# A gated two-block network on one Trainium2 core: a quarter of the u product moved behind the v products, and the last two gate rows packed

## The chip, the cores and the metric

The kernel is one program on one core of a Trainium2 chip. The time is the device time of the core in microseconds. The kernel before took 1697.69 us (median of three runs, 1696.17 to 1700.99).

Names: TensorE (PE) multiplies matrices into PSUM, ScalarE (ACT) evaluates functions, VectorE (DVE) does elementwise work, POOL (GpSimd) and SP issue DMAs. `G`, `M` and `T` are the PSUM tiles here, `ring` is a buffer of four slots in SBUF through which all weights pass.

## The reference

Two blocks over 256 tokens of 1024 features, everything in float32. The first block has two layers: an mLSTM mixer and, in layer 1, a spatial gating unit, each followed by a feed forward net. All mixers and nets have a norm in front and one behind, with scale, shift and gate rows made from a conditioning vector c. The change touches layer 1:

```python
mod = silu(c) @ ada_w[i] + ada_b[i]                  # 6 rows of 1024 for each layer
sh1, sc1, g1, sh2, sc2, g2 = split(mod, 6)
h = rmsnorm(x, norm_g[i, 0]) * (1 + sc1) + sh1
# i == 1: spatial gating
z = gelu(h @ b_w_in + b_b_in)                        # 1024 -> 4096
u, v = split(z, 2)                                   # 2048 each
v = layernorm(v, ln_g, ln_b)
sv = einsum('gts,bnsgc->bntgc', tril(ws), v) + bs    # chunks of 128 tokens, 16 groups
y = (u * sv) @ b_w_out                               # 2048 -> 1024
x = x + g1 * rmsnorm(y, norm_g[i, 1])
h = rmsnorm(x, norm_g[i, 2]) * (1 + sc2) + sh2
x = x + g2 * rmsnorm(square(relu(h @ ffn_w1[i])) @ ffn_w2[i], norm_g[i, 3])
```

The second block (attention over selected keys, a convolution, and a sum over picked expert rows) is not touched.

## The kernel before

**Units and halves.** The weights are cut into units (the table `UNITS`), each of two halves of 1 MB. The products of layer 1's gating are `b_u` (4 units, one for each 512 columns of u), `b_v` (4 units) and `b_out` (two output blocks `nb`, with four halves each). The rows of `mod` come from the `ada...` units: `ada1d` holds the scale and shift of the second norm pair, `ada1e` and `ada1g` the two halves of the row g2 of layer 1.

**High and low parts.** Most products run as three: the weights and the activations are each split into a high part (fp32r) and the rest. For each weight half of the units in `SPLIT`, ScalarE copies ring to `whi` (L608), VectorE subtracts to `wlo` (L1676), and TensorE multiplies hi by hi, hi by lo, lo by hi. `whi` and `wlo` have two places each, so ScalarE may split half q only when TensorE has used half q - 2 (`split_used`). VectorE's subtraction is what releases the ring slot (`raw_free`). The activations have such pairs too: `hTh`, `hTl`, and for the gated values `uhT` (L803, ScalarE) and `ulT` (L2149, VectorE, function `gated_low`, which signals `u_low`).

**The ring.** SP issues one DMA per half, in the order that `ring_order` writes down: the order of the units, with some halves moved forward (`AHEAD`). Slots go round: half number h takes slot h modulo 4 here, and SP waits until the half before in that slot has been released. SP does this in order, so a wait holds all that is behind it. A half of an unsplit unit is released by TensorE's products; the two halves of a column unit (`ada1d`, `ada1f` ...) are released together.

**Two forms of a mod row.** `modulation_columns` (L1053) packs the 128x128 array in four column groups of 32: 32 matmuls of 128 columns give 512 outputs, each group of 32 rows holding 128 of them. `pick_columns` on VectorE picks scales and shifts as columns, `gate_row` makes a row of gate (bias and gain applied), which POOL sends through memory and spreads over the partitions (`spread_row`). The other form, `modulation`, multiplies the whole array, 16 matmuls of 256 columns for each half, so that the row already stands on all partitions; VectorE adds it to a bias row and multiplies the gain in later (`gain_row`). `ada1e` and `ada1g` use the other form.

**The stage around the change,** in program order. TensorE: four units of b_u (L997), ws_sums(0), ada1f and b_v in turn (L1007), `modulation` of ada1e, then `mixed_tokens(0)`, ada1d(0), `mixed_tokens(1)`, ada1d(1), then b_out, `modulation` of ada1g, and norm(3) with the transposes (L1142), then up1. `mixed_tokens(r)` are the sv products of half r of the 16 groups, of token chunk 0 into `M` (L1327) and of chunk 1 into `T` (L1331). ScalarE: gelu of u (L786) and of v (L796), one Sqrt for the layer norm (L798), the copies to `uhT`, then `post`. VectorE: statistics of v (L2083), normalizing (L2113), `gate(t, r)` (eight instructions L2131, one product L2141), `gated_low`, `pick_columns` of ada1d(r) (L1737, L1744), the splits of b_out, `post(2)` and `norm(3)`. In `post` ScalarE squares y and takes the root (L683, L699), VectorE multiplies the row (L1853), takes the reciprocal (L1870) and adds to x (L1876); in `norm(3)` it scales an identity (L1799), by which the transposes multiply.

Of the kernel before, what the change touches and what calls it, by code (L numbers as in the profile page):

```python
# [12 lines left out]
P = 128  # L13
# [40 lines left out]
SPLIT = ("a_qk", "a_v", "a_o", "a_out", "up0", "down0", "b_u", "b_v", "b_out", "up1", "down1", "qi", "qkv", "glu",  # L54
# [7 lines left out]
BLOCKS = [(name, FEWER.get(name, n)) for name, n in UNITS]  # L62
# [13 lines left out]
def starts(table):  # L76
    out, at = {}, 0
    for name, n in table:
# [7 lines left out]
SPLIT0 = starts([(name, 2 * n * (name in SPLIT)) for name, n in UNITS])  # L86
ROWS = {"ada0b": 0, "ada0e": 2, "ada1c": 4, "ada1h": 5}
# [21 lines left out]
AHEAD = {("ada0e", 0): ("down0", 2), ("ada1c", 0): ("b_u", 1), ("ada1f", 0): ("b_v", 2), ("ada1e", 0): ("b_out", 2),  # L109
         ("ada1g", 0): ("up1", 1)}  # L110
# [10 lines left out]
def ring_order():  # L121

    order = [(name, j) for name, j, _ in OPENING]
    for name, n in UNITS:
# [21 lines left out]
PAIRED = [RAW[name, 2 * i] for name, n in UNITS if name in COLUMNS for i in range(n) if (name, 2 * i) in RAW]  # L146
FIRST = ("a_qk", "up0", "b_u", "up1", "qi")
RAW_OF = [RAW[name, i] for name, n in UNITS if name in SPLIT for i in range(2 * n)]
# [45 lines left out]
def slot_source(wpack, name, j):  # L194

    h0 = 2 * UNIT0[name]
# [22 lines left out]
def build(nc, A, out):  # L219
    with ExitStack() as ctx:  # L220
# [122 lines left out]
        rbias = carve(modf, 0, (6, P))  # L343
        rgain = carve(modf, 6 * P, (6, P))
# [12 lines left out]
        gain1 = carve(arena, 11264, (D,))  # L357
# [64 lines left out]
        row_dram = nc.dram_tensor("gate_rows", (6, 4 * P), F32, kind="Internal").ap()  # L422
# [78 lines left out]
        def _(pool):  # L501
# [20 lines left out]
            for u in range(6):  # L522
# [9 lines left out]
            pool.wait_ge(sem("columns0"), 1)  # L532
            load(mod_part(1, 5), A["ada_b"][1, 5 * D:].partition_broadcast(P), "l_mod1")

            def spread_row(u):
# [4 lines left out]
                part = mod_part(*((0, 2), (0, 5), (1, 2))[u // 2])[:, u % 2 * 512:(u % 2 + 1) * 512]  # L540
# [14 lines left out]
            load(gain1, A["norm_g"][1, 3].partition_broadcast(P), "l_gain")  # L555
            for u in (4, 5):
# [36 lines left out]
        def _(act):  # L593
# [82 lines left out]
            def post(name):  # L676
# [9 lines left out]
                for nb in range(2):  # L686
                    for j in range(2 * parts * nb + 2, min(2 * parts * (nb + 1) + 2, 4 * parts)):
# [94 lines left out]
            for u in range(4):  # L782
                split("b_u" if u < 3 else "b_v", (u + 1) % 4)
                b = block_done(act, "b_u", u)
# [199 lines left out]
        def _(pe):  # L984
# [33 lines left out]
            def modulation(b, half, w, xT):  # L1018

                return product(G[:, b % 2, 0, half * 256:(half + 1) * 256], lambda k: xT[:, k, :], lambda k: w[:, k, :])  # L1020

            def modulation_columns(name, units=None):

                for i in units or range(dict(UNITS)[name]):
# [52 lines left out]
            def simple(kind, xT, name, n=None, u0=0, ready=None):  # L1077
                for i in range(u0, u0 + (n or dict(UNITS)[name])):
# [262 lines left out]
            simple(modulation, cB, "ada1e")  # L1341
# [7 lines left out]
            simple(modulation, cB, "ada1g")  # L1349
# [292 lines left out]
        def _(dve):  # L1642
# [74 lines left out]
            def modulation(name, i):  # L1717
                l, first = ADA[name]
# [929 lines left out]
```

## Time and profile before

| what | value |
|---|---|
| runs before, median (lowest, highest) | 1697.69 us (1696.17, 1700.99) |
| profiled execution, its time | 1694.57 us |
| its span | 1692.8 us |
| TensorE busy | 1511.9 us, 89% |
| VectorE busy | 1053.5 us, 62% |
| ScalarE busy | 522.8 us, 31% |
| mean granted clock of TensorE | 0.989 |

Times in the tables of the trace are in microseconds from the start of the span. A row of a timeline gives the start, the length, the engine, the line and the operation, the tile written and the tiles read, the size and the number of instructions that it merges; in brackets stands the idle time before it and what ended it. A float32 matmul (not fp32r) is two passes and counts twice in such rows: 32 matmuls of L1053 stand as x64. The chain of waits names at each time the work that everything later hung on. The granted clock is 1.00 at 2.4 GHz and 0.50 at 1.2 GHz.

### The profile page before, as it was taken

How to read it: one execution, taken by the hardware profiler on the slowest of the kernel's cores; microseconds unless marked ns; L12 is line 12 of the kernel's file. 1: busy time of each engine (PE TensorE's matmuls, PEld its weight loads, DVE VectorE, ACT ScalarE, POOL GpSimd, SP SyncE). 2: the span in 40 equal slices, each digit the busy share in tenths (PEclk: the TensorE clock that was granted, in tenths of full speed). 3: DMA queues.
4: the chain of work that ended last, by engine and by line, in shares of the span. 5: the costliest groups of instructions: out<-in, count | busy, mean ns of one | idle time of the engine just before them, and what ended most of it. 6: DMA issues, size and time to landing. Idle time of an engine off the chain costs nothing.

```text
span 1692.8 us, 20453 instructions
## 1 busy us (share of the span) xinstructions
PE 1511.9 (89%) x8155; PEld 1060.9 (63%) x8155; DVE 1053.5 (62%) x1855; ACT 522.8 (31%) x724; POOL 518.3 (31%) x575
## 2 busy tenths in 40 slices
PE   5999999999999999999999997777777778987787
PEld 4977899879887999879777596322222223432234
DVE  3376655445485665454898579867676757665453
ACT  3444454334333444343412221211212121212111
POOL 3000000000000000000000045677777777777770
PEclk9999999999999999999999998799999999999999
DMA  9768556758665545554432469999999999999993
GB/s 360 261 231 309 220 189 211 246 201 314 257 238 191 182 174 191 183 196 150 151 125 87 174 251 420 417 418 417 418 418 418 418 418 419 418 418 418 419 418 133
DMA packets 115721, 486.53 MB, mean 287 GB/s; under 512 B 13192, under 2 KB 13376, under 8 KB 99248
## 3 DMA queue, kind: packets, MB, share of 16 engines
q0 software_dynamic: 78032, 281.88, 41.4%
q1 hardware_dynamic: 37600, 203.44, 33.2%
q8 instruction: 59, 0.97, 0.2%
q14 instruction: 30, 0.25, 0.0%
HBM read 484.18 MB, written 1.07 MB: 287 GB/s over the span
## 4 chain that ended last, share of the span: by engine, by line
PE 50%; DVE 15%; POOL 15%; DMA 12%; issue 6%; ACT 2%; SPq 0%; POOLq 0%; DVEq 0%; ACTq 0%
PE G L1007 21%; PE G L997 19%; POOL late L586 7%; POOL mod L586 3%; DMA mod<-in_peer_v,mod 3%; DMA ybuf<-in_peer_v,mod 2%; DMA ybuf<-in_peer_u,mod 2%; PE M L1586 2%; POOL arena L586 2%; POOL ybuf L586 2%; DVE late L2488 1%; DMA late<-in_wpack 1%; DVE wlo L1676 1%; DMA arena<-in_peer_v,mod 1%; DVE mod L2488 1%
## 5 line engine op out<-in xcount | busy, mean ns | idle before, releaser
L1676 DVE TENSOR_TENSOR wlo<-ring,whi 128x2048 fp32r<-128x2048 f32 x120 | 275.0, 2292 | 273.5 <-ACT whi L608 273.1
L608 ACT ACTIVATE whi<-ring 128x2048 fp32r<-128x2048 f32 x120 | 229.4, 1912 | 358.4 <-PE G L1007 197.7
L1586 PE MATMUL M<-late,cB 128*128 128x512 f32 x480 | 233.6, 614 | 48.6 <-DMA late<-in_peer_v,mod 48.6
L2488 DVE SCALAR_TENSOR_TENSOR late<-late,G 128x1024 f32<-128x1024 f32 x128 | 154.0, 1219 | 90.5 <-DMA late<-in_peer_u,mod 90.5
L1586 PEld LDWEIGHTS M<-late,cB 128*128 128x128 f32 x480 | 83.0, 189 | 197.0 <-DMA late<-in_peer_v,mod 131.2
L932 ACT ACTIVATE cB<-consts,mod 128x128 f32<-128x128 f32 x240 | 90.2, 398 | 361.4 <-PE M L1586 357.8
L1586 PE MATMUL M<-mod,cB 128*128 128x512 f32 x240 | 119.3, 624 | 31.6 <-DMA mod<-in_peer_v,mod 29.1
L586 POOL DMA_INDIRECT late<-in_peer_u,mod x128 | 121.8, 952 | 42.0 <-issue 36.3
L586 POOL DMA_INDIRECT late<-in_peer_v,mod x128 | 121.3, 947 | 39.1 <-issue 33.3
L1586 PEld LDWEIGHTS M<-mod,cB 128*128 128x128 f32 x240 | 42.1, 192 | 106.1 <-DMA mod<-in_peer_v,mod 69.9
L997 PE MATMUL G<-hTh,wlo 128*128 128x256 f32 x760 | 108.2, 286 | 0.0
L997 PE MATMUL G<-hTl,whi 128*128 128x256 f32 x760 | 108.1, 286 | 0.0
L997 PE MATMUL G<-hTh,whi 128*128 128x256 f32 x760 | 107.1, 284 | 0.0
L503 POOL DMA_DIRECT2D mod<-in_wkiwi x1 | 0.5, 527 | 341.3 <-DVE xs L1876 341.3
L997 PEld LDWEIGHTS G<-hTh,wlo 128*128 128x128 f32 x760 | 99.6, 195 | 0.0
L997 PEld LDWEIGHTS G<-hTl,whi 128*128 128x128 f32 x760 | 99.3, 194 | 0.0
L997 PEld LDWEIGHTS G<-hTh,whi 128*128 128x128 f32 x760 | 98.3, 192 | 0.1
L2488 DVE SCALAR_TENSOR_TENSOR mod<-mod,G 128x1024 f32<-128x1024 f32 x64 | 76.2, 1218 | 26.5 <-DMA mod<-in_peer_u,mod 26.1
L1007 PE MATMUL G<-whi,fl 128*128 128x512 f32 x320 | 87.7, 395 | 2.2 <-DVE wlo L1676 1.3
L1007 PE MATMUL G<-whi,fh 128*128 128x512 f32 x320 | 87.7, 395 | 1.1 <-ACT mod L709 1.1
L538 POOL DMA_DIRECT2D gate_rows<-mod x6 | 3.5, 578 | 249.5 <-DVE mod L1787 249.5
L586 POOL DMA_INDIRECT mod<-in_peer_u,mod x64 | 60.1, 939 | 46.2 <-DVE mod L2488 17.9
(421 smaller groups left out, 2494.9 us busy)
## 6 DMA issues: line engine op xcount, KB each, us to landing
ring<-in_wpack SPq DMA_DIRECT2D x182, 1024.0 KB, 5.3
mod<-in_wpack SPq DMA_DIRECT2D x6, 1024.0 KB, 8.0
late<-in_wpack SPq DMA_DIRECT2D x4, 1024.0 KB, 20.7
late<-in_peer_u,mod POOLq DMA_INDIRECT x128, 11.7
late<-in_peer_v,mod POOLq DMA_INDIRECT x128, 11.7
mod<-gate_rows POOLq DMA_DIRECT2D x6, 256.0 KB, 5.7
xs<-in_x SPq DMA_DIRECT2D x1, 1024.0 KB, 12.9
arena<-in_wsT POOLq DMA_DIRECT2D x1, 1024.0 KB, 10.5
```

The costliest lines, as they stand in the source:

```text
L503: pool.dma_start(dst, src).then_inc(sem(name), 16)
L538: pool.dma_start(row_dram[u].rearrange("(j n) -> j n", j=4), rbias[0:P:32, u, :]).then_inc(sem("row_out"), 16)
L586: nc.gpsimd.indirect_dma_start(out=rowbufs[j].rearrange("p a n -> p (a n)"), out_offset=None, in_=(A["peer_u"], A["peer_v"])[kind], in_off ...
L608: nc.scalar.activation(whi[:, q % 2, :], ring[:, SLOT[raw], :], ACT.Copy).then_inc(hi_done, 1)
L932: nc.scalar.activation(diags[:, k % DIAGS, :], ident, ACT.Copy, scale=actv[:, t, n:n + 1]).then_inc(sem("diag_made"), 1)
L997: ins = nc.tensor.matmul(dst, lhs(k), rhs(k), start=(first and k == 0), stop=(last and k == DC - 1))
L1007: ins = nc.tensor.matmul(dst, lhs(t, k0 + k), w[:, :, k, :], start=(first and n + k == 0), stop=(last and n == 2 and k == 3))
L1586: ins = nc.tensor.matmul(M[:, nb, :], diags[:, k % DIAGS, :], rowbufs[g % GBUF][:, nb, :], start=(n == 0), stop=(n == NSEL - 1))
L1676: V.tensor_tensor(wlo[:, q % 2, :], ring[:, SLOT[raw], :], whi[:, q % 2, :].bitcast(F32), ALU.subtract).then_inc(raw_free[SLOT[raw]], 1)
L2488: V.scalar_tensor_tensor(out=row, in0=row, scalar=1.0, in1=G[:, t, :, :], op0=ALU.mult, op1=ALU.mult, accum_out=dots[:, t, n:n + 1]).then_ ...
```

## The change

Three things are changed.

1. The unit order `RUN`: b_u has three units, and its fourth quarter of columns becomes a unit `b_w` behind b_v (same weights, same split products, same gelu, later). It stands where `modulation` of ada1e stood.
2. ada1e and ada1g are computed by `modulation_columns` and `gate_row`, POOL spreads them (rows 6 and 7 of `gate_rows`), and both stand between b_out and norm(3), with three warm matmuls between. `modulation`, `modulations`, `gain_row` and their two loads of whole rows are gone. VectorE makes the first gate row in front of norm3's columns and the second behind them.
3. The splits of b_out are placed anew on ScalarE and VectorE, and the halves ahead in the ring: b_out(0,0) and (0,1) are loaded in front of ada1d.

```diff
+LAST_U = 3
+RUN = [unit for name, n in UNITS if name not in ("ada1e", "ada1g")
+       for unit in {"b_u": [("b_u", LAST_U)], "b_v": [("b_v", 4), ("b_w", 1)],
+                    "b_out": [("b_out", 4), ("ada1e", 1), ("ada1g", 1)]}.get(name, [(name, n)])]
...
-ROWS = {"ada0b": 0, "ada0e": 2, "ada1c": 4, "ada1h": 5}
+ROWS = {"ada0b": 0, "ada0e": 2, "ada1c": 4, "ada1h": 5, "ada1e": 6, "ada1g": 7}
...
-AHEAD = {("ada0e", 0): ("down0", 2), ("ada1c", 0): ("b_u", 1), ("ada1f", 0): ("b_v", 2), ("ada1e", 0): ("b_out", 2),
-         ("ada1g", 0): ("up1", 1)}
+AHEAD = {("ada0e", 0): ("down0", 2), ("ada1c", 0): ("b_u", 1), ("ada1f", 0): ("b_v", 2), ("ada1d", 0): ("b_out", 2),
+         ("ada1e", 0): ("up1", 1)}
...
-            pool.wait_ge(sem("columns0"), 1)
-            load(mod_part(1, 5), A["ada_b"][1, 5 * D:].partition_broadcast(P), "l_mod1")
...
-            load(gain1, A["norm_g"][1, 3].partition_broadcast(P), "l_gain")
-            for u in (4, 5):
+            for u in range(4, 8):
                 spread_row(u)
...
+            for u in range(LAST_U):
+                split(*(("b_u", u + 1) if u + 1 < LAST_U else ("b_v", 0)))
+                u_gelu(u)
             for nb in range(4):
-                if nb < 3:
-                    split("b_v", nb + 1)
-                else:
-                    split("b_out", 0)
+                split(*(("b_v", nb + 1) if nb < 3 else ("b_w", 0)))
                 read_out(act, "b_v", nb)
...
             nc.scalar.activation(lnstd, mv[:, :, 1], ACT.Sqrt, bias=epsc).then_inc(sem("ln_std"), 1)
+            split_one("b_out", 0, 0)
+            u_gelu(LAST_U)
             for r in range(2):
                 for t in range(TT):
+                    if r == 1:
+                        split_one("b_out", t, 1 - t)
...
-            post("b_out")
+            post("b_out", 3)
...
             simple(wide, hT, "b_v", 2, 2)
-            simple(modulation, cB, "ada1e")
+            simple(rows, hT, "b_w")
             mixed_tokens(0)
...
-            simple(modulation, cB, "ada1g")
+            modulation_columns("ada1e")
+            warm(M[:, 0, :], 3)
+            modulation_columns("ada1g")
             norm(3)
...
+                if n == 3:
+                    gate_row("ada1e", 0)
                 if n < 5:
                     x_parts(f"norm{n}", evac, n)
                     split_one(FIRST[n], 0, 1)
...
                     elif n == 3:
-                        modulations("ada1g")
+                        gate_row("ada1g", 0)
...
-            split_one("b_out", 0, 1)
+            split_one("b_w", 0, 1)
             statistics(3)
...
-            modulations("ada1e")
-            for i in range(4):
-                read_out(dve, "b_u", i)
+            split_one("b_out", 0, 0)
...
             for r in range(2):
                 for t in range(TT):
                     gate(t, r)
+                if r == 1:
+                    long_lows("b_out", 2, 3)
                 for t in range(TT):
                     gated_low(t, r)
                 pick_columns("ada1d", r)
+                if r == 0:
+                    split_one("b_out", 0, 1)
             bias_columns("ada1d")
-            long_lows("b_out", 2, 4)
+            long_lows("b_out", 3, 4)
             scale_column(1, 1)
             long_lows("b_out", 4, 6)
             y_rows(2, 0)
             long_lows("b_out", 6, 8)
             post(2)
             norm(3)
-            gain_row()
```

The order of VectorE's instructions from the first gate of r = 0 to the first gate of r = 1, in the kernel before. L2131 and L2141 are `gate`, L2149 is `gated_low`, L1737 and L1744 are the pick of ada1d(0).

```order
265 L2131 SCALAR_TENSOR_TENSOR arena<-T,mod 128x128 x3
266 L2131 SCALAR_TENSOR_TENSOR arena<-T,mod 128x128 [waits t_ready]
267 L2131 SCALAR_TENSOR_TENSOR arena<-T,mod 128x128 x3
268 L2141 TENSOR_TENSOR arena<-arena 128x8x128 [waits t_free0,t_free1]
269 L2149 TENSOR_TENSOR fh<-arena,fl 128x1024 [waits u_high,gated]
270 L2149 TENSOR_TENSOR fh<-arena,fl 128x1024 [waits u_high]
271 L1737 TENSOR_TENSOR mod<-G,mod 128x128 [waits raw_free1]
272 L1744 TENSOR_REDUCE small<-mod 128x4 [waits g_free1]
273 L2131 SCALAR_TENSOR_TENSOR arena<-M,mod 128x128 [waits m_ready,dve_step]
```

The same place in the changed kernel (line numbers of that kernel):

```order
265 L2116 SCALAR_TENSOR_TENSOR arena<-T,mod 128x128 x3
266 L2116 SCALAR_TENSOR_TENSOR arena<-T,mod 128x128 [waits t_ready]
267 L2116 SCALAR_TENSOR_TENSOR arena<-T,mod 128x128 x3
268 L2128 TENSOR_TENSOR arena<-arena 128x8x128 [waits g_free0,g_free1,t_free0,t_free1]
269 L2136 TENSOR_TENSOR fh<-arena,fl 128x1024 [waits u_high,gated]
270 L2136 TENSOR_TENSOR fh<-arena,fl 128x1024 [waits u_high]
271 L1730 TENSOR_TENSOR mod<-G,mod 128x128 [waits raw_free3]
272 L1737 TENSOR_REDUCE small<-mod 128x4 [waits g_free0]
273 L1682 TENSOR_TENSOR wlo<-ring,whi 128x2048 [waits hi_done,dve_step]
274 L2116 SCALAR_TENSOR_TENSOR arena<-M,mod 128x128 [waits m_ready]
```

Row 273 is the low part of b_out(0,1). It stood ahead of the layer norm's last statistics; now it stands between the two halves of the gating.

SP's DMAs from ada1d on, in the changed kernel; rows 103 to 106 are the four halves of ada1d (slots 2, 3, 0, 1), rows 107 and 108 are b_out(1,0) and (1,1):

```order
101 L492 DMA ring<-in_wpack 128x2x1024 [waits raw_free0]
102 L492 DMA ring<-in_wpack 128x2x1024 [waits raw_free1]
103 L492 DMA ring<-in_wpack 128x2048 [waits raw_free2]
104 L492 DMA ring<-in_wpack 128x2048 [waits raw_free3]
105 L492 DMA ring<-in_wpack 128x2048 [waits raw_free0]
106 L492 DMA ring<-in_wpack 128x2048 [waits raw_free1]
107 L492 DMA ring<-in_wpack 128x2x1024 [waits raw_free3,raw_free2]
108 L492 DMA ring<-in_wpack 128x2x1024 [waits raw_free3]
```

Rows 101 and 102 load b_out(0,0) and (0,1) into slots 0 and 1, and rows 105 and 106, ada1d(1), wait for those two halves to be split. In the kernel before, slots 0 and 1 behind b_out were taken by ada1d(0), and ada1d(1) took slots 2 and 3 behind ada1e:

```order
101 L486 DMA ring<-in_wpack 128x2x1024 [waits raw_free0]
102 L486 DMA ring<-in_wpack 128x2x1024 [waits raw_free1]
103 L486 DMA ring<-in_wpack 128x2048 [waits raw_free2]
104 L486 DMA ring<-in_wpack 128x2048 [waits raw_free3]
105 L486 DMA ring<-in_wpack 128x2048 [waits raw_free0]
106 L486 DMA ring<-in_wpack 128x2048 [waits raw_free1]
107 L486 DMA ring<-in_wpack 128x2048 [waits raw_free2]
108 L486 DMA ring<-in_wpack 128x2048 [waits raw_free3]
```

There rows 103 and 104 are ada1e, 105 to 108 are ada1d.

TensorE behind the last sv products, in the changed kernel (L1335 is `mixed_tokens(1)`, L1057 is ada1d(1), L1015 is b_out(0,0)):

```order
565 L1335 MATMUL T<-arena 128x128 [waits t_free0]
566 L1335 MATMUL T<-arena 128x128 x3
567 L1057 MATMUL G<-ring,cB 32x128 [waits raw_full1,raw_full0,g_free1]
568 L1057 MATMUL G<-ring,cB 32x128 x31
569 L1015 MATMUL G<-whi,fl 128x512 [waits u_low,raw_free0,g_free0]
```

The order of these is that of the kernel before; what is waited for is now slots 0 and 1.

## Rows read from the trace of the kernel before

**Rows 1.** The page: busy time, and shares of the chain of waits.

```profile
PE 1511.9 (89%) x8155; PEld 1060.9 (63%) x8155; DVE 1053.5 (62%) x1855; ACT 522.8 (31%) x724; POOL 518.3 (31%) x575
...
PE 50%; DVE 15%; POOL 15%; DMA 12%; issue 6%; ACT 2%; SPq 0%; POOLq 0%; DVEq 0%; ACTq 0%
```

**Rows 2.** Chain of waits, 374 to 600 us: start, length, what.

```profile
390.86 43.21 PE G L997 x360
...
478.03 2.29 DVE wlo L1676
...
519.69 33.86 PE G L1007 x144
553.55 6.91 PE G L997 x32
560.46 0.91 PE T L1142 x8
```

**Rows 3.** Timeline of PE, 374 to 600 us.

```profile
486.70 7.07 PE L997 MATMUL G<-ring,cB 128*128 128x256 f32 x32
494.70 2.02 PE L1327 MATMUL M<-arena 128*128 128x128 f32 x16 [0.93 <-DVE arena L2113]
...
504.11 1.95 PE L1053 MATMUL G<-ring,cB 128*32 128x128 f32 x64
...
547.79 1.10 PE L1007 MATMUL G<-whi,fl 128*128 128x512 f32 x4
...
553.39 7.07 PE L997 MATMUL G<-ring,cB 128*128 128x256 f32 x32
```

**Rows 4.** Timeline of DVE, 374 to 600 us.

```profile
484.75 2.29 DVE L1676 TENSOR_TENSOR wlo<-ring,whi 128x2048 fp32r<-128x2048 f32 x1
...
497.35 2.16 DVE L2131 SCALAR_TENSOR_TENSOR arena<-M,mod 128x128 f32<-128x128 f32 x8
...
506.93 0.29 DVE L1744 TENSOR_REDUCE small<-mod 128x4 f32<-128x128 f32 x1
...
514.23 2.36 DVE L2149 TENSOR_TENSOR fh<-arena,fl 128x1024 fp32r<-128x1024 f32 x2
...
550.00 2.29 DVE L1676 TENSOR_TENSOR wlo<-ring,whi 128x2048 fp32r<-128x2048 f32 x1 [3.31 <-ACT whi L608]
...
555.04 0.17 DVE L1870 RECIPROCAL small<-small 128x1 f32<-128x1 f32 x1
...
559.66 0.29 DVE L1799 TENSOR_SCALAR mod<-consts,small 128x128 f32<-128x128 f32 x1
```

**Rows 5.** Timeline of ACT, 374 to 600 us.

```profile
401.53 1.28 ACT L786 ACT_TABLE_LOAD   x1
...
412.94 1.55 ACT L786 ACTIVATE arena<-G,small 128x256 f32<-128x256 f32 x4
...
458.17 1.92 ACT L608 ACTIVATE whi<-ring 128x2048 fp32r<-128x2048 f32 x1 [5.39 <-DMA ring<-in_wpack]
...
554.37 0.29 ACT L699 ACTIVATE small<-small 128x1 f32<-128x1 f32 x1
```

**Rows 6.** SP's loads of the ring, 430 to 570 us: time to landing.

```profile
DMA to landing us min/median/max: 4.7/5.0/11.0
```

**Rows 7.** Timeline of SP, 450 to 455 us.

```profile
451.83 3.27 SPq L486 DMA_DIRECT2D ring<-in_wpack  x4
```

**Rows 8.** Timeline of PE, 10 to 60 us.

```profile
18.10 3.21 PE L1053 MATMUL G<-ring,cB 128*32 128x128 f32 x64 [3.12 <-DMA ring<-in_wpack]
...
22.93 1.98 PE L1147 MATMUL M<-consts 128*128 128x512 f32 x4
...
50.41 3.64 PE L1186 MATMUL M<-wgate,hT 128*128 128x16 f32 x32
```

**Rows 9.** Stretch of 3 us: busy time of each engine, granted clock, DMA.

```profile
core 0: us, PE busy (x) PEld busy (x) DVE busy (x) ACT busy (x) POOL busy (x), PEclk, DMA share, GB/s
55.00:58.00 3.00, 3.00 (x16) 3.00 (x16) 0.35 (x3) 2.90 (x5) 0.00 (x0) 0.50 1.01 423
```

More of the change, by code:

```diff
@@ L51 @@
          ("glu", 2), ("qkv", 3), ("gates", 4), ("att", 1), ("conv", 1), ("out", 2), ("peer_q", 4), ("ple", 2)]
-SPLIT = ("a_qk", "a_v", "a_o", "a_out", "up0", "down0", "b_u", "b_v", "b_out", "up1", "down1", "qi", "qkv", "glu",
+LAST_U = 3
+RUN = [unit for name, n in UNITS if name not in ("ada1e", "ada1g")
+       for unit in {"b_u": [("b_u", LAST_U)], "b_v": [("b_v", 4), ("b_w", 1)],
+                    "b_out": [("b_out", 4), ("ada1e", 1), ("ada1g", 1)]}.get(name, [(name, n)])]
+SPLIT = ("a_qk", "a_v", "a_o", "a_out", "up0", "down0", "b_u", "b_v", "b_w", "b_out", "up1", "down1", "qi", "qkv", "glu",
          "out")
@@ L123, in ring_order @@
     order = [(name, j) for name, j, _ in OPENING]
-    for name, n in UNITS:
+    for name, n in RUN:
         for i in range(n):
@@ L194, in slot_source @@
 def slot_source(wpack, name, j):
+    if name == "b_w":
+        name, j = "b_u", 2 * LAST_U + j
     h0 = 2 * UNIT0[name]
@@ L521, in _ @@
             load(bif[:, :], A["b_if"].partition_broadcast(P), "l_bif")
-            for u in range(6):
+            for u in range(8):
                 i, n = u // 2, u % 2 * 512
@@ L674, in norm, with post @@
                 split_one(FIRST[n], 0, 1)
-            def post(name):
+            def post(name, done=2):
                 p, parts = POSTS.index(name), LONG.get(name, 0)
@@ L686, in post @@
                 for nb in range(2):
-                    for j in range(2 * parts * nb + 2, min(2 * parts * (nb + 1) + 2, 4 * parts)):
+                    for j in range(max(done, 2 * parts * nb + 2), min(2 * parts * (nb + 1) + 2, 4 * parts)):
                         split_one(name, j // 2, j % 2)
@@ L781, in _, with u_gelu @@
             act.wait_ge(sem("l_small"), 112)
-            for u in range(4):
-                split("b_u" if u < 3 else "b_v", (u + 1) % 4)
-                b = block_done(act, "b_u", u)
+            def u_gelu(u):
+                b = block_done(act, *(("b_u", u) if u < LAST_U else ("b_w", 0)))
                 for c in range(4):
@@ L1016, in rows @@
                 return ins
-            def modulation(b, half, w, xT):
-                return product(G[:, b % 2, 0, half * 256:(half + 1) * 256], lambda k: xT[:, k, :], lambda k: w[:, k, :])
             def modulation_columns(name, units=None):
-                for i in units or range(dict(UNITS)[name]):
+                for i in units or range(dict(RUN)[name]):
                     b, part, _ = place(name, i)
@@ L1077, in simple @@
             def simple(kind, xT, name, n=None, u0=0, ready=None):
-                for i in range(u0, u0 + (n or dict(UNITS)[name])):
+                for i in range(u0, u0 + (n or dict(RUN)[name])):
                     b = BLOCK0[name] + i
@@ L1715, in turned_in @@
                     ins.then_inc(t_free[n % 2], 1)
-            def modulation(name, i):
-                l, first = ADA[name]
-                dve.wait_ge(sem("l_mod1"), 16)
-                b, at = block_done(dve, name, i), first + i
-                part = mod_part(l, at // 2)[:, at % 2 * 512:(at % 2 + 1) * 512]
-                block_read(V.tensor_tensor(part, part, G[:, b % 2, 0, :], ALU.add), name, i)
-                read_out(dve, name, i)
-            def modulations(name):
-                for i in range(dict(UNITS)[name]):
-                    modulation(name, i)
             def pick_columns(name, i):
@@ L1774, in gate_row @@
                 if u == 0:
-                    dve.wait_ge(sem("l_rows"), 192)
+                    dve.wait_ge(sem("l_rows"), 256)
                 b = block_done(dve, name, i)
@@ L2062, in _ @@
             V.tensor_tensor(wsT, wsT, bcast(upper, 1, GG), ALU.mult).then_inc(sem("ws_masked"), 1)
-            for u in (1, 2, 3):
+            for u in range(1, LAST_U):
                 split("b_u", u)
@@ L2090, in _ @@
                 else:
-                    split_one("b_out", 0, 0)
+                    split_one("b_w", 0, 0)
                 b = block_done(dve, "b_v", nb)
@@ L2139, in gate @@
                         dve.wait_ge(t_free[n % 2], n // 2 + 1)
+                for i in (2 * r, 2 * r + 1):
+                    read_out(dve, *(("b_u", i) if i < LAST_U else ("b_w", 0)))
                 u = uT[:, 8 * r:8 * r + 8, t * P:(t + 1) * P]
```

25 lines of the change are left out of this document (9 added, 16 removed).

## The prediction, written before the result was known

> **What bounds the kernel now.** I read the page's busy shares first, then the chain of waits, then the engines' own timelines between 376 and 570 us, the stage that the change touches, and last the DMA landings and the granted clock. TensorE is busy 89% of the span [rows 1]. In this stage the chain of waits runs on TensorE in long pieces: 43.21 us of u products without a gap, and after the gating 33.86 us of b_out [rows 2]. Between them, from 478.03, it leaves TensorE for VectorE and comes back only at 519.69, when the weight half b_out(1,0) has its low part [rows 2]. Two stretches of the old `modulation` (32 matmuls, 7.07 us each, 6.91 to the next row) stand in waits: the one at 486.70 covers the statistics of the layer norm, and TensorE still idles 0.93 us behind it; the one at 553.39 covers the chain post, norm3 [rows 2, 3]. So the gating stage is bound by VectorE, from 484.75 to 519.6, and the rest by TensorE.
>
> **A u quarter as cover instead of the modulation.** Four quarters of u stay four; 96 matmuls of 43.21/360 us are 11.52 us each [rows 2]. Up to the end of the v products everything comes 11.52 us earlier. The new unit b_w cannot start before its first half's low part, which stands in VectorE's order where b_out(0,0)'s stood: end 484.75 + 2.29 = 487.04, less 11.52 = 475.52 [rows 4]. TensorE runs b_w from 475.56 to 487.08. The statistics and the four normalizing instructions, gate start 497.35 in the trace less 11.52 = 485.8, lie wholly beside it. Group sums and the sv products then start at 487.08; 16 passes take 2.02 us [rows 3], so the first gate starts at 489.13 against 497.35: 8.22 us won. The gelu of b_w (1.55 us for four instructions, and a table load of 1.28 [rows 5]) sits on ScalarE while that engine has nothing to copy: its first copy waits for the first gate, 3.4 us after b_w's end.
>
> **What the gates then wait for.** r = 0 takes VectorE from 497.35 to 507.22, 9.87 us [rows 4], so it ends at 499.00. Now the order matters. The split of b_out(0,1), which stood in front of the gates, now stands behind this pick of the columns: it ends at 499.03 + 2.29 = 501.32, the length as in [rows 4]. That instruction releases ring slot 1, and slot 1 is where the second half of `ada1d`(1) is to land. Before, this load went into a slot that the old ada1e had freed, and TensorE did not wait for it (the row at 504.11 has no idle time [rows 3]). TensorE needs it in front of all of b_out, since the products of ada1d(1) stand there in its order. It arrives there at 487.08 + (504.11 - 494.70) = 496.49 [rows 3]. The load is issued at 501.36. Landings in this stretch took 4.7 us at least, 5.0 in the median and 11.0 at most [rows 6]; the one issued at 451.83 as the first of several in a row was awaited until 458.17, 6.3 us [rows 5, 7]. This load too is followed at once by b_out(1,0) and b_out(1,1), which queue behind it on SP, so I take the row nearest in kind, 6.3: 507.66. The bounds are 506.1 and, with 11.0, 512.4. TensorE stands idle for 11.2 us (9.6 to 15.9).
>
> The clock: the trace has one place where TensorE did next to nothing before it fell, 3.64 us of 16-column matmuls at 50.41, and the granted clock read 0.50 (1.2 GHz) from 55 to 58 us although the engine was busy again [rows 8, 9]. The same 64 passes of a column group take 1.95 us at 1.00 and 3.21 us at the low level, right after an idle time of 3.12 [rows 3, 8]. Here it has nothing at all to do for over 9 us, so I take 3.2 for ada1d(1), with 1.95 as the other end. The Trainium skill, "TensorE: Matmul & The Clock Gate", Part 1 ("The HAM clock gate"), says that the half clock is the default state and activity releases it, and that a pause puts the engine back. It speaks against this change. By it the sum is the one taken here; if the clock held, the sum would be 1.3 us less.
>
> From there the steps are in line, because ScalarE may split b_out(1,0) only when TensorE has used b_out(0,0):
> - ada1d(1) 507.66 to 510.9;
> - first half step of b_out, 553.39 - 547.79 = 5.60 us [rows 3], to 516.5;
> - ScalarE's high part 1.92 [rows 5], VectorE's low part 2.29, the two gated lows 2.36 [rows 4], and some 0.1 of hand-overs between them: 6.7, to 523.2. TensorE's second half step, 5.60, lies beside this.
>
> Before, this point was 519.69 [rows 2]. So 3.5 us later in place of 8.2 earlier; the bounds are 0.6 (landing 4.7, full clock: 506.1 + 1.9 + 5.6 + 6.7 = 520.3) and 8.2 (landing 11.0). From here b_out takes its 33.86 us as before [rows 2]: the next half, b_out(1,1), can be split from the end of the second half step, is ready 4.3 us later, and is wanted 6.7 later.
>
> **The end of the stage.** The two packed gate rows cost 1.95 each, as ada1d [rows 3], the three warm matmuls 3/2 of the two at 22.93 [rows 8] = 3.0: 6.9 in all, beside the chain post, norm3. That chain, from 553.55 to the second scaled identity at 559.66 + 0.29, was 6.40 long and hidden behind 6.91 [rows 2, 4]. One thing is added to it. ScalarE's last table is now that of gelu, so the first Sqrt of this post needs a load, and the order shows it behind the wait for the square. It is 1.28 us [rows 5]; the Sqrt would end at 554.37 + 0.29 + 1.28 = 555.94, and VectorE's reciprocal stood at 555.04 [rows 4, 5], so the chain grows by 0.93 to 7.37 with the hand-over. That is 0.46 more than 6.91: the 13.8 us of modulation are gone from TensorE and nothing comes of it here. If the table load hid itself, 0.47 less than 6.91 would be left; both ends are kept. The cover holds if the last load, ada1g's second half, lands: it is issued when up1(0,0) has its low part, 1.3 us before the end of b_out, lands 3.4 to 5.0 after it [rows 4 to 6], and 1.95 on top is under 7.37.
>
> The Trainium skill, "ScalarE: Activation LUTs", "What ACT_TABLE_LOAD costs", adds a drain of about 1.38 us to the load of 1.28, 2.66 for a switch. The row at 401.53 is a load between two instructions with 1.28 and no drain to be seen; the row decides. By the page's figure this edit would cost 1.38 us more.
>
> **Costed at nothing.** The first product and sum of a gate row on VectorE (0.6 us) falls into the time in which VectorE waits for norm3's transposes (559.95 to 561.4, [rows 2, 4]: they start at 560.46 and take 0.9); the second, and the 1.9 us saved by the old row sums and gain, lie under up1, where TensorE is gapless. POOL's four more small row loads are issued in the opening, long before VectorE reads the first gate row. Two broadcast loads of 0.5 MB go; the chain of waits stays on TensorE where they ran, so 0, and not below, since nothing on the chain waited for them. The two new spreads land while up1 runs, and their reader is the last post, behind up1 and down1.
>
> **Sum.** +3.5 + 0.5 = +4.0 us; bounds +0.1 (0.6, and -0.5 with a hidden table load) and +8.7. The profiled execution took 1694.57 us (span 1692.8), so 1698.6; the median of the runs before is 1697.69, 3.1 above it, and I forecast a median: 1697.69 + 4.0 = 1701.7. The measurement tells about 0.3%, 5.1 us, from no change, so this is "no change" with a lean to slower.
>
> **Rivals.**
> 1. *The ring does not hold TensorE* (the load comes in time, or is not the one I think). Then b_out goes on when VectorE is through: 489.13 + (516.59 - 497.35) [rows 4] + two splits of 2.29 = 512.95, against 519.69: -6.7, and with +0.5 -6.3 us, 1691.4. For it: all the rows of durations. Against it: slot 1 and the orders of SP, VectorE and TensorE shown with the change, which leave no other way. 12 in 100.
> 2. *The clock stays down after the idle time.* If TensorE is still at 1.2 GHz through the first half step of b_out, 5.60 us become 9.2 (the column group's ratio 3.21/1.95 = 1.65 gives +3.6), and all of it is on the line above: +7.6, 1705.3, slower. It decides from some 1.1 us of low clock beyond ada1d(1). For it: three busy microseconds at 0.50 [rows 9]. Against: the 3.2 us of ada1d(1) are themselves busy. 18 in 100.
> 3. *Forecast*, +1 to +5: 70 in 100.
>
> From these: faster 0.12, slower 0.20 (rival 2, and the forecast's upper edge), the rest 0.68. The range leaves out rival 1 and the upper end of rival 2: 1692.5 to 1706.5; the forecast's own is 1698.5 to 1703.
>
> **What would show it.** The next trace should have: TensorE idle for about 11 us in front of ada1d(1)'s products, released by a ring DMA; the split of b_out(0,1) ending 5 to 6 us before that; a second, shorter idle (1.1 us) before b_out's third half step; granted clock 0.50 somewhere at 507 to 511; first gate near 489; b_out ending near 557; an ACT_TABLE_LOAD of 1.28 us in the last post of this stage and 7.4 us from b_out's end to norm3's transposes. I am wrong if that idle time is missing, if b_out ends before 553, or if the clock stays at 1.00.

## The result, and the profile after

| | before | changed kernel |
|---|---|---|
| median of 17 runs each | 1696.22 us | 1701.11 us |
| lowest, highest | 1694.16, 1700.99 | 1698.72, 1704.14 |
| ratio, 95% interval | | 1.0025 [1.0018, 1.0032] |
| profiled execution: time, span | 1694.57, 1692.8 | 1698.72, 1696.9 |

The changed kernel is 4.2 us slower by the ratio (0.0025 x 1696.2), with all of the interval above 1; the ratio lies inside the 0.3% that was named as the bound of "no change", and the upper end of its interval just outside. The forecast was 1701.7 and +4.0. It started from a median of three runs, 1697.69; from the median of 17 the same +4.0 would have given 1700.2.

The page of the changed kernel has nearly the same shares as [rows 1]:

```profile
PE 1507.6 (89%) x8225; PEld 1055.4 (62%) x8225; DVE 1052.1 (62%) x1856; ACT 525.3 (31%) x726; POOL 522.0 (31%) x581
```

TensorE is busy 4.3 us less, and the kernel takes 4.2 us more: so its idle time in the span has grown by 8.4 us (180.9 to 189.3). The chain of waits cannot be compared with [rows 2], because in this trace it can be followed back only to 967 us, behind this stage. So the stage is read from TensorE's timeline. Columns: start, length in us, engine, line, operation, output<-input, tile, count, idle time before it with what ended it.

```profile
380.61 2.05 PE L1146 MATMUL T<-mod,xs 128*128 128x128 f32 x16 [0.67 <-DVE mod L1785]
...
473.95 1.19 PE L1005 MATMUL G<-hTh,whi 128*128 128x256 f32 x8 [0.32 <-DVE wlo L1682]
...
485.54 1.95 PE L1331 MATMUL M<-arena 128*128 128x128 f32 x16
...
504.68 3.64 PE L1057 MATMUL G<-ring,cB 128*32 128x128 f32 x64 [9.76 <-DMA ring<-in_wpack]
508.25 1.78 PE L1015 MATMUL G<-whi,fl 128*128 128x512 f32 x4
...
521.53 1.16 PE L1015 MATMUL G<-whi,fl 128*128 128x512 f32 x4 [1.22 <-DVE fh L2136]
...
555.16 1.96 PE L1057 MATMUL G<-ring,cB 128*32 128x128 f32 x64
...
562.71 2.05 PE L1146 MATMUL T<-mod,xs 128*128 128x128 f32 x16 [0.94 <-DVE mod L1785]
```

From the top: norm2's first transposes; the start of b_w, the u quarter that moved; the group sums that the first gate waits for; ada1d(1) behind 9.76 us of nothing, released by a ring DMA, where the kernel before had no idle time [rows 3]; the first half step of b_out; its third half step behind 1.22 us for VectorE; the first packed gate row; and norm3's first transposes. The 64 passes of ada1d(1) take 3.64 us here, and the same 64 at 555.16 take 1.96.

VectorE, to be laid beside [rows 4]:

```profile
487.52 2.16 DVE L2116 SCALAR_TENSOR_TENSOR arena<-M,mod 128x128 f32<-128x128 f32 x8 [1.84 <-PE M L1331]
...
497.08 0.29 DVE L1737 TENSOR_REDUCE small<-mod 128x4 f32<-128x128 f32 x1
...
497.45 2.29 DVE L1682 TENSOR_TENSOR wlo<-ring,whi 128x2048 fp32r<-128x2048 f32 x1
499.65 2.15 DVE L2116 SCALAR_TENSOR_TENSOR arena<-M,mod 128x128 f32<-128x128 f32 x8
...
516.82 2.29 DVE L1682 TENSOR_TENSOR wlo<-ring,whi 128x2048 fp32r<-128x2048 f32 x1 [10.24 <-ACT whi L610]
519.03 2.36 DVE L2136 TENSOR_TENSOR fh<-arena,fl 128x1024 fp32r<-128x1024 f32 x2
...
557.75 0.16 DVE L1857 RECIPROCAL small<-small 128x1 f32<-128x1 f32 x1 [1.07 <-ACT small L701]
```

The gates start at 487.52 and not at 497.35, and the split of b_out(0,1) stands behind the pick of the columns, at 497.45. Then VectorE, which bounded this stage, stands idle for 10.24 us: it is TensorE now that is late, and with it ScalarE's high part of b_out(1,0) that releases the instruction at 516.82. The SP queue (499 to 502 us), the landings of the ring's loads between 430 and 570 us, and the granted clock (columns of the last view: stretch, its length, busy time and count of each engine, granted clock, DMA share, GB/s):

```profile
499.76 1.34 SPq L492 DMA_DIRECT2D ring<-in_wpack  x3
```

```profile
DMA to landing us min/median/max: 4.8/5.0/10.4
```

```profile
core 0: us, PE busy (x) PEld busy (x) DVE busy (x) ACT busy (x) POOL busy (x), PEclk, DMA share, GB/s
498.00:500.00 2.00, 0.00 (x0) 0.00 (x0) 2.00 (x3) 0.00 (x0) 0.00 (x0) 0.83 0.00 0
500.00:508.00 8.00, 3.32 (x64) 3.22 (x64) 6.42 (x17) 1.06 (x1) 0.00 (x0) 0.50 0.90 347
508.00:510.00 2.00, 2.00 (x13) 1.48 (x6) 0.00 (x0) 0.00 (x0) 0.00 (x0) 0.61 0.74 221
510.00:520.00 10.00, 10.00 (x45) 7.95 (x43) 3.18 (x2) 2.87 (x2) 0.00 (x0) 1.00 0.50 203
...
55.00:58.00 3.00, 3.00 (x28) 3.00 (x27) 0.35 (x2) 2.79 (x5) 0.00 (x0) 1.00 1.00 416
```

SP issues three loads back to back from 499.76, as soon as the split has ended (497.45 + 2.29). The DMA engines, with nothing to move between 498 and 500, start only then. Asked one by one, the three loads landed 4.8, 6.9 and 9.0 us after their issue. The granted clock is 0.50 (1.2 GHz) from 500 to 508, which is inside the idle time and through ada1d(1), and back at 1.00 after 510.

**How single traces are compared here.** The last row of that view is the same stretch as [rows 9]: the clock was 0.50 there in the trace of before and 1.00 in this one, and no instruction of it is touched by the change. Norm2's transposes start at 382.34 in the one and at 380.61 in the other. Such dips move the whole rest of a trace, so times of two traces are compared from norm2's first transposes, A (380.61 above), to b_out's third half step, S (521.53), and to norm3's first transposes, T (562.71):

| kernel | A | A to S | S to T | A to T | against before | ratio of times [95%] |
|---|---|---|---|---|---|---|
| before | 382.34 | 137.35 | 40.61 | 177.96 | | |
| changed | 380.61 | 140.92 | 41.18 | 182.10 | +4.14 | 1.0025 [1.0018, 1.0032] |
| e1_ring | 380.85 | 134.28 | 41.19 | 175.47 | -2.49 | 0.9988 [0.9978, 0.9999] |
| e2_split | 382.27 | 132.94 | 41.18 | 174.12 | -3.84 | 0.9976 [0.9967, 0.9985] |
| e3_warm | 384.06 | 138.72 | 41.18 | 179.90 | +1.94 | 1.0011 [1.0001, 1.0021] |
| e4_table | 380.88 | 140.85 | 40.17 | 181.02 | +3.06 | 1.0023 [1.0013, 1.0032] |
| e5_behind | 382.74 | 133.42 | 41.17 | 174.59 | -3.37 | 0.9992 [0.9983, 1.0001] |
| e6_packed | 382.87 | 138.36 | 40.33 | 178.69 | +0.73 | 0.9996 [0.9987, 1.0005] |
| e7_all | 385.25 | 130.71 | 40.17 | 170.88 | -7.08 | 0.9958 [0.9945, 0.9972] |
| e8_split_table | 382.69 | 132.93 | 40.17 | 173.10 | -4.86 | 0.9963 [0.9950, 0.9977] |

A alone lies anywhere between 380.61 and 385.25, with no product, split or read-out changed ahead of it; S to T repeats to 0.02 us among the kernels that have that part in common. So the whole loss lies in this stage: +4.14 us in the traces, 3.57 of it in front of S and 0.57 behind, against 4.2 us in the times.

### The profile page after: what moved, and what is told of

Its sections match the earlier page's. It is cut to its first block and busy times, and to the rows that moved or that the text cites. A ratio compares the mean times of both kernels' runs of the same rounds, so it can differ in the third digit from the quotient of the medians.

```text
span 1696.9 us, 20602 instructions
## 1 busy us (share of the span) xinstructions
PE 1507.6 (89%) x8225; PEld 1055.4 (62%) x8225; DVE 1052.1 (62%) x1856; ACT 525.3 (31%) x726; POOL 522.0 (31%) x581
## 5 line engine op out<-in xcount | busy, mean ns | idle before, releaser
L1015 PE MATMUL G<-whi,fl 128*128 128x512 f32 x320 | 88.3, 397 | 1.2 <-DVE fh L2136 1.2
L1015 PE MATMUL G<-whi,fh 128*128 128x512 f32 x320 | 87.6, 395 | 1.1 <-ACT mod L711 1.1
L1592 PE MATMUL M<-arena,cB 128*128 128x512 f32 x120 | 59.1, 615 | 15.6 <-DMA arena<-in_peer_v,mod 15.6
```

Of the source, the lines that this page charges most:

```text
L1015: ins = nc.tensor.matmul(dst, lhs(t, k0 + k), w[:, :, k, :], start=(first and n + k == 0), stop=(last and n == 2 and k == 3))
L1592: ins = nc.tensor.matmul(M[:, nb, :], diags[:, k % DIAGS, :], rowbufs[g % GBUF][:, nb, :], start=(n == 0), stop=(n == NSEL - 1))
```

## The experiments

The theory: the load of ada1d(1)'s second half goes into the slot that the late split of b_out(0,1) releases, TensorE waits for it and comes back at half clock, and that eats all that the earlier gates brought. The rivals: the time goes to something else in the gating (VectorE's or ScalarE's new order), to the clock alone, or to the packed gate rows and the missing cover.

**e1_ring: the ring's order undone.** ada1d(0) goes ahead of b_out(0,0) and (0,1) in the ring, ada1d(1) behind them as in the changed kernel, so that ada1d(1) goes behind ada1d(0) in slots 0 and 1, which TensorE frees itself, and no longer behind the split of b_out(0,1).

```diff
-AHEAD = {("ada0e", 0): ("down0", 2), ("ada1c", 0): ("b_u", 1), ("ada1f", 0): ("b_v", 2), ("ada1d", 0): ("b_out", 2),
+AHEAD = {("ada0e", 0): ("down0", 2), ("ada1c", 0): ("b_u", 1), ("ada1f", 0): ("b_v", 2), ("ada1d", 1): ("b_out", 2),
```

> The changed kernel with one line altered: b_out(0,0) and (0,1) are loaded behind ada1d(0) instead of in front of it, so ada1d(1) goes into slots that TensorE frees itself; the order on TensorE, VectorE and ScalarE stays. Theory (the ring holds TensorE through the late split of b_out(0,1)): ada1d(1) lands near 498 instead of 504.6, TensorE idles 3 us or less in front of it, the third half step of b_out starts near 512.2 instead of 521.5, and the kernel is 9 us faster than the changed one and 5 us faster than the kernel before (ratio to before near 0.997). Rival (VectorE's longer row of work between the gates is what costs, the load only hides beside it): the third half step stays within 2 us of 521.5 and the ratio to before stays above 1.001.

Measured: 0.9988 [0.9978, 0.9999], 1694.93 us, 6.2 us faster than the changed kernel by the medians. TensorE's timeline:

```profile
498.96 3.56 PE L1057 MATMUL G<-ring,cB 128*32 128x128 f32 x64 [3.82 <-DMA ring<-in_wpack]
502.45 1.21 PE L1015 MATMUL G<-whi,fl 128*128 128x512 f32 x4
...
515.13 1.17 PE L1015 MATMUL G<-whi,fl 128*128 128x512 f32 x4 [1.26 <-DVE fh L2136]
```

The wait falls from 9.76 to 3.82 us, and A to S from 140.92 to 134.28. The edit only reorders loads, so the ring is what the changed kernel waits for. But S was expected near 512.2 and came at 515.13, and the gain on before is 2.5 us where 5 had been expected: a load still comes 3.8 us late, and even behind that short wait the 64 passes take 3.56 us in place of 1.95. The load is ada1d(1)'s second half. TensorE frees its slot with ada1d(0) at 491.4, SP issues it at 491.88 as the second of three in a row, and it landed 6.9 us later, at 498.8.

**e2_split: the split in front of the gates.** The order in the ring stays; ScalarE and VectorE split b_out(0,1) ahead of the first gate.

```diff
             u_gelu(LAST_U)
+            split_one("b_out", 0, 1)
...
-                    if r == 1:
-                        split_one("b_out", t, 1 - t)
+                    if (r, t) == (1, 1):
+                        split_one("b_out", 1, 0)
...
             split_one("b_out", 0, 0)
+            split_one("b_out", 0, 1)
...
                 pick_columns("ada1d", r)
-                if r == 0:
-                    split_one("b_out", 0, 1)
```

> The changed kernel with the split of b_out(0,1) moved in front of the gates on ScalarE and VectorE, the ring order as it is. Theory: ada1d(1) lands near 496.5, before TensorE has need of it; the gates start 3.9 us later because the low part waits for b_w's gelu, the third half step of b_out starts near 513.2, 8.4 us faster than the changed kernel and 4 faster than before (ratio near 0.9975). Rival (VectorE's work is the cost): the same work in another place gives the same end, within 2 us of the changed kernel.

Measured: 0.9976 [0.9967, 0.9985], 1693.66 us.

```profile
495.17 2.05 PE L1332 MATMUL M<-arena 128*128 128x128 f32 x16 [2.40 <-DVE arena L2118]
...
499.71 1.95 PE L1058 MATMUL G<-ring,cB 128*32 128x128 f32 x64
...
515.21 1.16 PE L1016 MATMUL G<-whi,fl 128*128 128x512 f32 x4 [1.26 <-DVE fh L2138]
```

```profile
492.96 2.15 DVE L2118 SCALAR_TENSOR_TENSOR arena<-M,mod 128x128 f32<-128x128 f32 x8
...
510.50 2.29 DVE L1683 TENSOR_TENSOR wlo<-ring,whi 128x2048 fp32r<-128x2048 f32 x1 [0.72 <-ACT whi L610]
```

No wait for the ring is left, ada1d(1) is at full clock (1.95), and A to S is 132.94. The place of one split, on ScalarE and VectorE, decides over 8.0 us of the stage. Rival 1 of the prediction, that the ring does not hold TensorE, put S at 512.95 with A at 382.34, which is 130.6 us apart and has both splits of 2.29 behind the first gate. Here the first gate starts at 492.96, 3.90 us later behind A than rival 1 had it, because the split in front of it waits for the gelu of b_w on ScalarE. One split fewer stands behind the gate (-2.29), and VectorE waits 0.72 us for ScalarE's copy of b_out(1,0). That makes 132.9, and 132.94 was measured.

**e3_warm: work in the idle time.** The wait stays; nine warm matmuls on constants keep TensorE busy during it.

```diff
             mixed_tokens(1)
+            b = BLOCK0["ada1d"] + 1
+            block_free(b)
+            warm(G[:, b % 2, 1, :], 9)
             modulation_columns("ada1d", (1,))
```

> The changed kernel with nine warm matmuls (about 8.4 us) in TensorE's idle time in front of ada1d(1); nothing else moves. Theory (the clock falls in this idle time and costs 1.7 us in ada1d(1) and 0.7 in the first group of b_out): granted clock 1.00 through the stage, ada1d(1) in 1.95 us, 2.3 us faster than the changed kernel, ratio to before near 1.001. Rival (the low clock beside a wait costs nothing, since other engines set the pace): no difference to the changed kernel, 1.0025.

Measured: 1.0011 [1.0001, 1.0021], 1699.61 us.

```profile
498.23 7.89 PE L1151 MATMUL G<-consts 128*128 128x512 f32 x18
508.21 1.95 PE L1057 MATMUL G<-ring,cB 128*32 128x128 f32 x64 [2.09 <-DMA ring<-in_wpack]
...
522.78 1.16 PE L1015 MATMUL G<-whi,fl 128*128 128x512 f32 x4 [1.22 <-DVE fh L2139]
```

ada1d(1) starts as late as before, 124.15 us behind A against 124.07. From there to S it takes 14.57 us in place of 16.85, with the granted clock at 1.00 in every stretch from 496 to 512. So the low clock costs 2.28 us. The clock alone as the cause falls: without its cost the kernel is still 1.9 us slower than before, with the gates 8 us earlier.

**e4_table: the table load taken off the post's chain.** One more Sqrt, whose result nobody reads, stands on ScalarE in front of the post of b_out, where the engine is idle.

```diff
+            nc.scalar.activation(lnstd, mv[:, :, 1], ACT.Sqrt, bias=epsc)
             post("b_out", 3)
```

> The changed kernel with one more Sqrt on ScalarE directly behind the last copy of the gated values, so that the table is loaded there and not in the post. Theory: no table load behind b_out, the scaled identity 0.9 us earlier, transposes 6.6 us behind b_out's end instead of 7.5, 0.9 us faster than the changed kernel. Rival (a switch costs 2.66 us as the notes have it, drain included): 2 us or more faster.

Measured: 1.0023 [1.0013, 1.0032], 1701.13 us against 1701.11 for the changed kernel (from another set of runs). The time alone can't tell an effect of a microsecond. The traces can. ScalarE in the post, first in the changed kernel, then in this one:

```profile
555.26 0.60 ACT L685 ACTIVATE mod<-G 128x512 f32<-128x512 f32 x1 [3.60 <-PE G L1015]
555.76 0.19 ACT L685 ACTIVATION_READ_ACCUMULATOR mod<-G 128x1 f32 x1
556.03 1.28 ACT L701 ACT_TABLE_LOAD   x1
557.33 0.29 ACT L701 ACTIVATE small<-small 128x1 f32<-128x1 f32 x1
```

```profile
555.96 0.20 ACT L685 ACTIVATION_READ_ACCUMULATOR mod<-G 128x1 f32 x1
556.25 0.29 ACT L701 ACTIVATE small<-small 128x1 f32<-128x1 f32 x1
```

S to T goes from 41.18 to 40.17, and it is 40.17 again in e7_all and e8_split_table, the other two kernels without this load, while the four that have it and change only what lies in front of it show 41.17 to 41.19. The load costs 1.01 us. Without it TensorE has no idle time left in front of the transposes: the packed rows and warm matmuls then set the end of the stage.

**e5_behind: the waiting product moved behind work that needs no load.** ada1d(1)'s passes stand behind b_out's first half step; the late load itself stays.

```diff
+                    if (name, nb, s) == ("b_out", 0, 0):
+                        modulation_columns("ada1d", (1,))
...
             mixed_tokens(1)
-            modulation_columns("ada1d", (1,))
```

> The changed kernel with ada1d(1)'s products moved behind b_out's first half step on TensorE; ring order, splits and everything else stay, so its load still lands near 504.6. Theory (the late load costs because b_out stands behind it in TensorE's order): b_out starts at 497.4 when VectorE has picked ada1d(0), ada1d(1) runs at 504.7 to 506.6, the third half step starts near 512.2 instead of 521.5; 9.3 us faster than the changed kernel, ratio to before near 0.997. Rival (the late load itself or the split between the gates is the cost, wherever the products stand): within 2 us of the changed kernel.

Measured: 0.9992 [0.9983, 1.0001], 1694.64 us. TensorE, SP and ScalarE:

```profile
499.22 1.19 PE L1015 MATMUL G<-whi,fl 128*128 128x512 f32 x4 [2.18 <-DVE mod L1731]
...
506.97 1.95 PE L1057 MATMUL G<-ring,cB 128*32 128x128 f32 x64 [1.89 <-DMA ring<-in_wpack]
...
516.16 1.17 PE L1015 MATMUL G<-whi,fl 128*128 128x512 f32 x4 [1.47 <-DVE fh L2137]
```

```profile
501.88 1.33 SPq L492 DMA_DIRECT2D ring<-in_wpack  x3
```

```profile
509.43 1.92 ACT L610 ACTIVATE whi<-ring 128x2048 fp32r<-128x2048 f32 x1 [3.16 <-DMA ring<-in_wpack]
```

9.76 us of idle time become 2.18 and 1.89, and the clock holds. A to T is 7.5 us shorter than in the changed kernel, where 9.3 had been expected. ScalarE shows what was missed: it waits 3.16 us for b_out(1,0). That load is the second of the three at 501.88, behind ada1d(1)'s on SP, though its own slot was free before; it landed 7.1 us after its issue. The ratio gives 1.4 us on before where the traces give 3.4; the interval reaches 2.9, so the two don't quite meet, and half a microsecond of it is open. Both say faster than the changed kernel by more than 5 us, so the rival (within 2 us of it) falls.

**e6_packed: only the packed gate rows, no moved u quarter.** `LAST_U` is 4, b_w is gone, the splits stand as before; the two packed rows, their spreads and the warm matmuls stay.

```diff
-LAST_U = 3
+LAST_U = 4
-       for unit in {"b_u": [("b_u", LAST_U)], "b_v": [("b_v", 4), ("b_w", 1)],
+       for unit in {"b_u": [("b_u", LAST_U)],
```

> The kernel before with the packed gate rows behind b_out alone: u keeps its four units in front of v, there is no b_w, the splits stand as before. Theory: TensorE idles some 7 us beside the layer norm's statistics, but this stage hangs on VectorE, which loses 0.6 us of row sum; behind b_out the chain is 6.44 long in place of 6.91 (no table load, since ScalarE does no gelu there): 1.1 us faster than before, up to 0.5 slower if the clock falls in the idle time and the sv products run at 1.2 GHz. Rival (the old modulation was needed as cover, and its place left empty costs): 3 us or more slower than before.

Measured: 0.9996 [0.9987, 1.0005], 1696.69 us, the same as before.

```profile
495.25 3.63 PE L1327 MATMUL M<-arena 128*128 128x128 f32 x16 [7.83 <-DVE arena L2095]
...
521.23 1.19 PE L1011 MATMUL G<-whi,fl 128*128 128x512 f32 x4 [1.30 <-DVE wlo L1677]
```

Without anything in the old `modulation`'s place TensorE idles 7.83 us in front of the group sums and does these 16 passes slowly (3.63 in place of 2.02), and A to S is 1.0 longer than before; S to T is 0.28 shorter. Expected were 1.1 us faster to 0.5 slower. The traces say 0.7 slower, and the ratio says 0.7 faster with an interval from 2.2 faster to 0.8 slower, so the rival, 3 us or more slower, falls. So the two rows of 7.07 us were cover and little else: taking them away is worth nothing, and putting a u quarter in the first one's place is worth something only if whoever waits next comes earlier too.

**e7_all: e1_ring, e4_table and e5_behind together.** The rival to "they add up" was that e1_ring and e5_behind take away the same wait, so that this kernel would be at most 1 us better than e5_behind.

> The changed kernel with three edits at once: b_out's first halves loaded behind ada1d(0), ada1d(1)'s products behind b_out's first half step, and the early Sqrt. Theory: no ring wait at all, b_out from 497.4 without a gap but for ada1d(1), the third half step near 511.3, transposes 6.6 behind b_out's end; 11 us faster than the changed kernel and 7 faster than before, ratio near 0.996. Rival (the parts do not add up, since VectorE's row of work ends at 511 in all of them): no more than 1 us faster than the one with the products behind alone.

Measured: 0.9958 [0.9945, 0.9972], 1690.04 us (5 runs): 7.1 us faster than before, 11 faster than the changed kernel.

```profile
501.74 1.20 PE L1016 MATMUL G<-whi,fl 128*128 128x512 f32 x4 [2.18 <-DVE mod L1732]
...
507.52 1.96 PE L1058 MATMUL G<-ring,cB 128*32 128x128 f32 x64
...
515.96 1.16 PE L1016 MATMUL G<-whi,fl 128*128 128x512 f32 x4 [0.70 <-DVE fh L2138]
...
556.13 2.05 PE L1149 MATMUL T<-mod,xs 128*128 128x128 f32 x16
```

No ring DMA ends an idle time here. A to S is 130.71, and the prediction's rival 1 had 130.6: this is the stage with the ring out of the way. A to T is 3.7 us shorter than in e5_behind, 1.0 of it from the table load, so the rival (1 us at most) falls.

**e8_split_table: e2_split and e4_table together**, the smaller edit to the same end.

> The changed kernel with the split of b_out(0,1) in front of the gates and the early Sqrt. Theory: third half step near 515.2 as with the split alone, transposes 0.9 us earlier behind b_out; 7.3 us faster than the changed kernel, ratio to before near 0.997, and 0.9 below the split alone. Rival (the table load is hidden in the noise of the clock): no difference to the split alone.

Measured: 0.9963 [0.9950, 0.9977], 1689.92 us (5 runs).

```profile
500.12 1.95 PE L1059 MATMUL G<-ring,cB 128*32 128x128 f32 x64
...
502.95 1.19 PE L1017 MATMUL G<-whi,fl 128*128 128x512 f32 x4 [0.87 <-DVE mod L1732]
...
515.62 1.18 PE L1017 MATMUL G<-whi,fl 128*128 128x512 f32 x4 [1.25 <-DVE fh L2139]
...
555.79 2.05 PE L1148 MATMUL T<-mod,xs 128*128 128x128 f32 x16
```

A to S and S to T are those of its two parts, 132.93 and 40.17. Both this kernel and e7_all beat the kernel before; the traces put e7_all 2.2 us ahead of this one, and their times, with overlapping intervals, don't tell them apart.

## Why the prediction was right

The mechanism, the sign and the sum held. Point by point, with the times of the trace after taken 1.73 us later where they stand beside a predicted one, because its A lies that much earlier:

| step | predicted | measured |
|---|---|---|
| group sums start (b_w's cover) | 487.08 | 487.27 |
| first gate | 489.13 | 489.25 |
| r = 0 on VectorE | 9.87 | 9.85 |
| b_out(0,1) released | 501.32 | 501.47 |
| load, issue to use | 6.3 (4.7 to 11.0) | 4.9 |
| TensorE idle | 11.2 (9.6 to 15.9) | 9.76 |
| ada1d(1) | 3.2 (1.95) | 3.57 |
| first half step, to ScalarE's copy | 5.60 | 6.55 |
| copy to third half step | 6.7 | 6.73 |
| third half step | 523.2 | 523.26 |
| third half step to norm3's transposes, against before | +0.46 | +0.57 |

- **The cover.** b_w hides the statistics: the gates start 8.1 us earlier than in the kernel before, 8.22 had been predicted. The limit by the low part of its first half was there, with 0.32 us of idle time at 473.95.
- **The ring.** Shown from two sides: e1_ring has TensorE's own ada1d(0) release the slot and e2_split has the same split release it earlier, and both turn a loss of 4.1 us in the traces into a gain of 2.5 and 3.8.
- **The landing was mis-sized, by 1.4 us.** 6.3 came from the load issued at 451.83 as the first of several [rows 5, 7]. This one was also the first of several, and TensorE took its data 4.9 us after the issue. The nearer row was the median of the landings in [rows 6], 5.0. What made the load at 451.83 take 6.3 is open: it did so in e6_packed too, while the same half of b_v landed in 4.8 to 5.2 us in the other eight kernels. Loads queued behind it do not explain it, since this one had two behind it and landed after 4.8. The load that pays for the queue is the second, as e1_ring (6.9) and e5_behind (7.1) showed.
- **The low clock was mis-sized, the other way.** It was costed at 1.3 us, all of it in ada1d(1). e3_warm measures 2.28: 1.68 in ada1d(1) (3.57 against 1.89 there, start to start; the row at 18.10 with its 3.21 us had the low clock for only part of its length, 0.50 up to 20 us and 0.82 from 20 to 22) and 0.60 in the half step behind it (6.55 against 5.95). The other 0.35 of the half step is not the clock, it is there in e3_warm too: the step was taken to the end of its products, and ScalarE's copy starts a little after that.
- So A to S came out at +3.57 where +3.5 was predicted, with 1.4 us too much in one term and 1.3 too little in two others. The sum is nearer than its terms deserve, and so is the time: 1701.7 against 1701.11 rests on a base that was 1.5 us too high.
- **Rival 2** (the clock low through the whole first half step, +3.6) was there in part. Its row [rows 9] does say that busy microseconds can run at 0.50, and 0.60 us of it came. The Trainium skill, "TensorE: Matmul & The Clock Gate", Part 1 ("The HAM clock gate"), has the half clock as the state to which a pause puts the engine back. The trace agrees: 0.50 from 500 to 508, beginning inside the idle time, and 1.00 after 510.
- **Rival 1** priced the stage rightly, but its condition did not hold in the changed kernel: e7_all reaches its point S to 0.1 us once the loads are out of the way.
- **The table load** was right in kind and size: predicted 0.93 longer for the post's chain, 1.01 measured by three kernels without it. The Trainium skill, "ScalarE: Activation LUTs", "What ACT_TABLE_LOAD costs", adds a drain of some 1.38 us. No run here shows one: from the end of the read at 555.95 to the Sqrt at 557.33 is 1.38 us in all, the load of 1.28 included.
- **Costed at nothing**, and rightly: the gate rows' sums on VectorE and the loads on POOL. The whole difference between the kernels by the ratio, 4.2 us, is found between A and T.

## What to carry to other kernels

- Where an instruction releases a buffer, moving the instruction moves a load, and behind it every load of that in-order queue and every product that stands behind the first reader. Before a split, a copy or a read-out is put later, ask which slot it frees, what is loaded there, and what waits behind that.
- Making one stretch 8 us earlier brings nothing until the next waiter is earlier too. The gain was 4.1 us by the ratio with the split alone put right (e2_split), 6.3 with the table load too (e8_split_table), and 7.1 with the ring's order, the order of the reader and the table (e7_all); the last two can't be told apart.
- An idle time in front of a burst of TensorE work is priced with the burst at half clock and some of what follows it. A cheap check is to fill the idle time with work whose result is not used and see how much comes back.

## What the hardware showed that was not expected

- An idle time of 3.82 us (e1_ring) was enough to have the 64 passes behind it take 3.56 us, as much as behind 9.76; behind 2.18 and 2.40 us (e5_behind, e7_all, e2_split) the next products ran at their usual length. These are single cases and no bound lies in them.
- The granted clock also falls without idle time, behind stretches of very narrow matmuls, in some executions and not in others. Behind the 3.64 us of 16-column matmuls at 50 us it read 0.50 in before's trace and 1.00 in that of the changed kernel. Behind the 8-column ones near 775 us both fell, but not alike: 0.50 over all of 780 to 786 in the changed kernel's trace, 0.57 over 778 to 782 and then 1.00 in before's:

```profile
780.00:786.00 6.00, 6.00 (x29) 6.00 (x29) 0.60 (x2) 0.00 (x0) 0.00 (x0) 0.50 0.29 117
```

```profile
778.00:782.00 4.00, 4.00 (x23) 4.00 (x23) 0.07 (x1) 0.00 (x0) 0.00 (x0) 0.57 0.30 123
782.00:786.00 4.00, 4.00 (x35) 4.00 (x35) 0.00 (x0) 1.16 (x1) 0.00 (x0) 1.00 0.02 4
```

  The first of these is worth 1.5 us between the two traces and the second 1.6, each taken from the start of the narrow matmuls to the next row at its usual length, and A differs by up to 4.6 us between the ten. The prediction knew only the first of the two places. What decides whether a dip comes is open. For effects of a few microseconds this makes the end of a single profile useless, and an anchor just in front of the change, with the ratio of many runs, necessary.
- Of the three loads of 1 MB issued in a row around ada1d(1)'s second half (from 499.76 in the changed kernel, and in the seven kernels made from it that have b_w), the first landed 4.8 to 5.0 us after its own issue, the second 6.9 to 7.1, and the third 9.0 to 10.6. The loads from 438.59 in the changed kernel took 4.9, 7.8 and 9.9.
